# Second matrices requested by ScalarE behind its own evictions instead of by SyncE

## The chip, the core and the metric

One core of a Trainium2 chip runs the whole program. The metric is the device time of one execution in microseconds; the median of a few executions counts. TensorE multiplies matrices into PSUM, ScalarE (ACT in the rows) and VectorE (DVE) read PSUM and write SBUF, GpSimd (POOL) does little here. SyncE (SP) computes nothing: it waits on semaphores and requests transfers. ScalarE can request transfers too, from a queue of its own.

## The reference

One decoder layer for 256 prompt tokens and 8 decode tokens (264 columns). First a mixer (projections, gated linear attention, a recurrent branch, output projection, layer norm), then a mixture of 32 experts of which each token uses four. All is float32. The part that matters here:

```
hgu = x[tokens of e] @ moe_w_gu[e] + moe_b_gu[e]      # 1024 x 2048
gate, up = min(hgu[:, :1024], 7), clip(hgu[:, 1024:], -7, 7)
act = (up + 1) * gate * sigmoid(1.702 * gate)
out = act @ moe_w_down[e] + moe_b_down[e]             # 1024 x 1024
y[tokens of e] += weight * out
```

The first matrix of an expert (gate and up) has 8 MB, the second (down) 4 MB. All 32 experts' weights, some 400 MB, have to be read from memory once.

## The kernel before

**Loop.** After the mixer come the experts in order, 64 token slots each, two experts (an even and an odd one) to a turn of the loop. `moe_loops` writes the same loop for each engine: turns 1 to 4, then a middle part `amid` on TensorE (some transposes and small products, no expert weights), then turns 5 to 14, with the last turn (experts 30 and 31) and the first (0 and 1) written out. A branch that would run more passes isn't taken with these inputs. On each engine the program is in order.

**TensorE, per expert n.** up(n): the gate and up products, 32 for each quarter of the first matrix (L1013, or L954 and L965 for experts 0 and 1), each block adds 1 to `gu_used`. Then small work while VectorE and ScalarE form the activation. Then down(n) (`down`, L934), each of 8 blocks adds 1 to `dn_used`. In the last turn (`last_pair`) the order is up(30), up(31), down(30), down(31); the last one takes its blocks by columns (L1123), and sums, layer norm and output follow.

**Buffers.** The first matrix has one buffer, `gu_w`, of four quarters (each 2 MB, two blocks): expert n+1's quarter can be requested when expert n's has been used. The second matrices have two: `dn_w` for even experts (two halves of 2 MB) and `dn_odd`, three pieces in `arena`, for odd ones (2, 1 and 1 MB). So expert n+2's second matrix can be requested when down(n) is done. In front of the last layer norm its parameters are loaded into gu_w (L540).

**Who requests.** Everything is requested by SyncE in one order (L419 for gu_w, L428 for dn_w, L438 for dn_odd): for each n the four quarters of the first matrix, each behind a wait for `gu_used`, and behind them the second matrix of the same n, behind waits for `dn_used`. At the end the order is gu(30), gu(31), dn(30), dn(31), the last 2 MB of dn(31) as four pieces of 512 KB with half the columns each (L536).

**ScalarE, per expert.** Sigmoid (L1329), the turned activation (L1334), for odd experts the gathered tokens of the next turn (L1317), and `output_rows` (L1348): it waits for all 8 blocks of down(n) and copies the products from PSUM.

Of the kernel before, what the change touches and what calls it, by code (L numbers as in the profile page):

```python
# [22 lines left out]
P = 128  # L23
D = 1024
NB = D // P
# [9 lines left out]
E = 32  # L35
SPLITS = 3
CAP = 64
PAIRS = E // 2
# [43 lines left out]
def build(nc, xT, w_in, w_branch, w_o, gla_w_a2, rg_w_a, rg_w_x, state_gla, pack, b_gu, ln2_g, ln2_b,  # L82
# [34 lines left out]
    with ExitStack() as ctx:  # L117
# [12 lines left out]
        dn_w = sb("dn_w", [P, NB, D])  # L130
# [61 lines left out]
        dn_odd = [blocks(slot(5, 0, 4 * D), 4), blocks(slot(3, 0, 2 * D), 2), blocks(slot(0, 0, 2 * D), 2)]  # L192
# [4 lines left out]
        HF = F // 2  # L197
# [129 lines left out]
        dn_even_in = [sem(f"dn_even_in{q}") for q in range(NB // 4)]  # L327
        dn_odd_in = [sem(f"dn_odd_in{i}") for i in range(3)]
# [3 lines left out]
        gu_used, dn_used = sem("gu_used"), sem("dn_used")  # L332
# [52 lines left out]
        def moe_loops(eng, body, amid=None, last=PAIRS - 1):  # L385
# [18 lines left out]
                body(rest + pair, pair)  # L404
            return rest + last

        block = ctx.enter_context(nc.Block())


        @block.sync  # L410
        def _(sp):
# [7 lines left out]
                sp.dma_start(gu_w[:, 2 * k:2 * k + 2, :], w_gu[0, bass.ds(e, 1), 2 * k * P:(2 * k + 2) * P, :]  # L419
                             .rearrange("e (p a) n -> (e p) a n", a=2)).then_inc(gu_in[k], 16)  # L420

            def down_rows(e, q):

                return w_down[0, bass.ds(e, 1), 4 * q * P:(4 * q + 4) * P, :].rearrange("e (p a) n -> (e p) a n", a=4)

            def load_even(q, e):

                sp.dma_start(dn_w[:, 4 * q:4 * q + 4, :], down_rows(e, q)).then_inc(dn_even_in[q], 16)  # L428

            def load_first(i):  # L430

                own = slice(i % 2 * 2, i % 2 * 2 + 2)
                sp.dma_start(dn_w[:, 2 * i:2 * i + 2, :], down_rows(0, i // 2)[:, own, :]).then_inc(dn_even_in[i // 2], 16)

            def load_odd(i, e):

                rows = (down_rows(e, 0), down_rows(e, 1)[:, 0:2, :], down_rows(e, 1)[:, 2:4, :])[i]
                sp.dma_start(dn_odd[i], rows).then_inc(dn_odd_in[i], 16)  # L438

            def load_one(half):  # L440

# [45 lines left out]
            for i in range(len(tiles) - 4, len(tiles)):  # L487
                sp.wait_ge(w_lo, 2 * i + 2)
                load_first(i % 4)
                if i == len(tiles) - 4:  # L490
                    wait_drained(sp, f"b0{NB - 1}")
                    load_odd(1, 1)
                    wait_filled(sp, f"b0{NB - 1}")
                    load_gu(3, 0)
            for p in range(SPLITS):
# [2 lines left out]
            wait_drained(sp, f"wo{NB - 1}")  # L498
            load_one(1)
            sp.wait_ge(lgt_full, 1)  # L500
            load_odd(2, 1)

            def next_gu(n, e):

                for k in range(NB // 2):
                    sp.wait_ge(gu_used, n * NB + 2 * k + 2 - NB)
                    load_two(k, e)

            def next_dn(n, e, odd):

                for i, used in enumerate((4, 6, 8) if odd else (4, 8)):
                    sp.wait_ge(dn_used, n * NB + used - 2 * NB)
                    (load_odd if odd else load_even)(i, e)

            def body(it, pair):
                for j in range(2):
                    e = j if pair is PAIRS - 1 else pair * 2 + 2 + j
                    next_gu(it * 2 + 2 + j, e)
                    next_dn(it * 2 + 2 + j, e, j)

            next_gu(1, 1)
            next_gu(2, 2)
            next_dn(2, 2, 0)
            next_dn(3, 3, 1)
            next_gu(3, 3)
            n = moe_loops(sp, body, last=PAIRS - 2) * 2 + 2
            for j in range(2):
                next_gu(n + j, E - 2 + j)
            next_dn(n, E - 2, 0)
            sp.wait_ge(dn_used, n * NB + 4 - NB)  # L530
            load_odd(0, E - 1)
            sp.wait_ge(dn_used, n * NB)
            for s in range(2):
                for i in range(2):
                    cols = slice(s * HF, (s + 1) * HF)
                    sp.dma_start(dn_odd[1 + i][:, :, cols], down_rows(E - 1, 1)[:, 2 * i:2 * i + 2, cols]  # L536
                                 ).then_inc(dn_cols_in[s][i], 16)
            sp.wait_ge(gu_used, (n + 1) * NB + 1)
            for i, row in enumerate((ln2_g, ln2_b)):
                sp.dma_start(ln2[:, i, :], row.partition_broadcast(P).rearrange("p a e -> p (a e)")).then_inc(ln2_in, 16)  # L540
# [593 lines left out]
        def _(sc):  # L1134
# [196 lines left out]
            def turned_act(n, act_rows=act_t):  # L1331

                sc.wait_ge(act_tr, n + 1)
                nc.scalar.copy(act_rows, ACTT.rearrange("p (c s) -> p c s", c=4)).then_inc(actt_ready, 1)  # L1334
# [9 lines left out]
            def output_rows(n, j):  # L1344

                sc.wait_ge(dn_used, n * NB + NB)
                for s in range(2):
                    last = nc.scalar.copy(eo[j * CAP:(j + 1) * CAP, s * HF:(s + 1) * HF], DOWN[s * CAP:(s + 1) * CAP, :])  # L1348
                last.then_inc(eo_ready, 1)

            def body(it, pair):
                for j in range(2):
                    n = it * 2 + j
                    sigmoid(n)
                    turned_act(n)
                    if j == 1:
                        gathered(it)
                    sc.wait_ge(scat_done, it * 5)
                    output_rows(n, j)

            for n in range(2):
                sigmoid(n)
                if n:
                    output_rows(0, 0)
                turned_act(n)
            gathered(0)
            output_rows(1, 1)
            it = moe_loops(sc, body)
            n = it * 2
            sigmoid(n)  # L1370
            turned_act(n)
# [650 lines left out]
```

## Time and profile before

| what | value |
|---|---|
| median of three executions | 1224.27 us (1224.22 to 1224.64) |
| the profiled execution: time, span | 1224.64 us, 1222.9 us |
| TensorE busy | 96% of the span |
| transfers | 457 MB, 374 GB/s over the span |
| loop over the experts | from about 290 us to the end |

Busy shares say little here: products are pipelined, so TensorE counts as busy while it is fed slowly. The GB/s by slice and the landing times of single transfers say whether the transfers stand still, and the chain says who waits for whom.

### The profile page before, as it was taken

To read this page: it belongs to the slowest core of one execution; us is meant where nothing else is said; L and a number is where in the kernel's file an instruction comes from. 1 tells how busy PE (TensorE), PEld (TensorE's weight loads), DVE (VectorE), ACT (ScalarE), POOL (GpSimd) and SP (SyncE) were. 2 spreads that over 40 slices of the span, in tenths; PEclk is the share of its full clock that TensorE was granted. 3 is DMA by queue.
4 is the path that set the end of the run, shared out by engine and by line. 5 is a ranking of instruction groups with operands and counts; after the bars stand their busy time and mean duration, and the time that the engine had idled before them with its cause. 6 is when DMAs were issued, how large, how long until landed. Compare 5 with 4: busy or idle time off the path is not lost.

```text
span 1222.9 us, 16586 instructions
## 1 busy us (share of the span) xinstructions
PE 1172.2 (96%) x6732; PEld 645.4 (53%) x6732; DVE 392.2 (32%) x717; ACT 280.0 (23%) x505; POOL 23.2 (2%) x47
## 2 busy tenths in 40 slices
PE   9999999999999999999999998999999999999996
PEld 8999789995434343435343443444343434343432
DVE  5888588753221212123212130311212121212114
ACT  5686454433111110101010101111011101010101
POOL 1000011001000000000000000000000000000000
PEclk9999999999999999998999999999999999999998
DMA  9736477976999999999999999999999999999995
GB/s 284 243 116 195 147 243 259 360 287 263 425 427 406 421 429 427 430 424 430 395 430 427 429 427 427 426 428 428 428 427 429 427 428 429 428 427 428 428 428 211
DMA packets 76829, 456.97 MB, mean 374 GB/s; under 512 B 5920, under 2 KB 44944, under 8 KB 49296
## 3 DMA queue, kind: packets, MB, share of 16 engines
q1 hardware_dynamic: 73888, 447.04, 89.6%
q0 software_dynamic: 2832, 9.28, 2.4%
q8 instruction: 31, 0.51, 0.2%
q14 instruction: 14, 0.11, 0.0%
q10 hardware_dynamic: 64, 0.03, 0.0%
HBM read 450.38 MB, written 5.95 MB: 373 GB/s over the span
## 4 chain that ended last, share of the span: by engine, by line
PE 67%; DMA 21%; DVE 7%; issue 3%; ACT 1%; SPq 0%; DVEq 0%; ACTq 0%
PE pool L1013 26%; DMA gu_w<-in_moe_w_gu 21%; PE pool L934 12%; PE pool L653 5%; PE pool L654 5%; PE pool L655 5%; PE ub L884 3%; DVE Sg L1840 2%; PE pool L915 1%; PE pool L954 1%; PE ob L965 1%; DVE arena L1837 1%; PE ob L1026 1%; ACT wh L1144 1%; PE ub L1026 1%
## 5 line engine op out<-in xcount | busy, mean ns | idle before, releaser
L1013 PE MATMUL pool<-gu_w,arena 128*64 128x512 f32 x1920 | 423.7, 596 | 13.9 <-DMA gu_w<-in_moe_w_gu 13.9
L1013 PEld LDWEIGHTS pool<-gu_w,arena 128*64 128x64 f32 x1920 | 137.7, 138 | 288.3 <-issue 255.0
L1830 DVE TENSOR_SCALAR arena<-pool 128x512 f32<-128x512 f32 x31 | 21.4, 692 | 605.9 <-PE pool L1013 601.1
L653 PE MATMUL pool<-xh,wh 128*128 128x264 f32 x568 | 164.0, 289 | 1.6 <-DVE arena L1427 0.6
L655 PE MATMUL pool<-xh,wl 128*128 128x264 f32 x568 | 161.0, 283 | 0.0
L1329 ACT ACTIVATE arena<-arena 128x512 f32<-128x512 f32 x32 | 20.2, 630 | 468.9 <-DVE arena L1830 468.9
L934 PE MATMUL pool<-dn_w,arena 128*64 128x512 f32 x512 | 113.6, 596 | 0.9 <-DVE arena L1830 0.9
L653 PEld LDWEIGHTS pool<-xh,wh 128*128 128x128 f32 x568 | 107.1, 188 | 8.5 <-issue 4.5
L654 PE MATMUL pool<-xl_most,wh 128*128 128x264 f32 x385 | 109.3, 284 | 0.0
L655 PEld LDWEIGHTS pool<-xh,wl 128*128 128x128 f32 x568 | 106.6, 188 | 0.0
L934 PE MATMUL pool<-arena 128*64 128x512 f32 x480 | 106.3, 595 | 0.0
L884 PEld LDWEIGHTS ub<-x_in,arena 128*128 128x128 f32 (+1 forms) x768 | 95.2, 195 | 19.0 <-issue 15.0
L884 PE MATMUL ub<-x_in,arena 128*128 128x128 f32 (+1 forms) x768 | 105.1, 289 | 0.0
L1407 DVE TENSOR_TENSOR wl<-dn_w,wh 128x1024 fp32r<-128x1024 f32 x72 | 87.8, 1223 | 47.3 <-ACT wh L1144 47.2
L1144 ACT CAST wh<-dn_w 128x1024 fp32r<-128x1024 f32 x72 | 75.4, 1047 | 37.9 <-PE pool L655 31.5
L1348 ACT COPY x_in<-pool 64x512 f32<-64x512 f32 x60 | 34.8, 579 | 212.6 <-PE pool L934 212.2
L934 PEld LDWEIGHTS pool<-dn_w,arena 128*64 128x64 f32 x512 | 35.4, 137 | 70.7 <-issue 70.7
L654 PEld LDWEIGHTS pool<-xl_most,wh 128*128 128x128 f32 x385 | 72.5, 188 | 0.0
L934 PEld LDWEIGHTS pool<-arena 128*64 128x64 f32 x480 | 33.2, 137 | 60.3 <-issue 59.9
L1317 ACT ACTIVATE arena<-ub,consts 128x128 f32<-128x128 f32 x124 | 46.7, 460 | 26.7 <-PE ub L884 26.7
L1334 ACT COPY arena<-pool 128x512 f32<-128x512 f32 x32 | 18.7, 585 | 84.3 <-PE pool L915 84.3
L654 PE MATMUL pool<-xl,wh 128*128 128x264 f32 x128 | 36.3, 283 | 0.0
(336 smaller groups left out, 861.9 us busy)
## 6 DMA issues: line engine op xcount, KB each, us to landing
gu_w<-in_moe_w_gu SPq DMA_DIRECT2D x124, 2048.0 KB, 19.4
dn_w<-in_moe_w_down SPq DMA_DIRECT2D x30, 2048.0 KB, 28.4
arena<-in_moe_w_down SPq DMA_DIRECT2D x32, 1024.0 KB, 26.7
arena<-in_moe_w_down SPq DMA_DIRECT2D x15, 2048.0 KB, 26.1
dn_w<-in_w_in SPq DMA_DIRECT2D x24, 1024.0 KB, 5.4
dn_w<-in_w_branch SPq DMA_DIRECT2D x8, 1024.0 KB, 5.4
gu_w<-in_moe_w_gu SPq DMA_DIRECT2D x8, 1024.0 KB, 8.4
gu_w<-in_state_gla POOLq DMA_DIRECT2D x8, 512.0 KB, 6.8
```

The lines of the kernel that those rows point to most:

```text
L653: mm(bank(name)[:, 0:T], h[:, k, :], high, start=(k == 0), stop=False)
L654: mm(bank(name)[:, 0:T], h[:, k, :], low, start=False, stop=False)
L655: last = mm(bank(name)[:, 0:T], l[:, k, :], high, start=False, stop=(k == NB - 1))
L884: last = mm(GATH[:, half, c * P:(c + 1) * P], ytok[0:rows, t, n // 2 * 2 * P + n % 2:(n // 2 + 1) * 2 * P:2], pick[0:rows, t, :], start=(t ...
L934: last = mm(out[s * CAP:(s + 1) * CAP, :], act_rows[:, k % 4, k // 4 * CAP:(k // 4 + 1) * CAP], block[:, s * HF:(s + 1) * HF], start=(k == ...
L1013: last = mm(out, xg[:, k, j * CAP:(j + 1) * CAP], gu_w[:, k, cols], start=False, stop=(k == NB - 1))
L1026: last = mm((SCAT, SCAT2)[d % 2][:, x, 0:T], eo[:, (2 * d + x) * P:(2 * d + x + 1) * P], swT, start=True, stop=True)
L1144: nc.scalar.copy(wh[p % SPLITS][:, :, :], raw_block(p)).then_inc(w_hi, 1)
L1317: return a(xg[:, n, :], view, ACT.Identity, bias=con("ln1_b2")[:, n:n + 1], scale=con("ln1_g2")[:, n:n + 1])
L1348: last = nc.scalar.copy(eo[j * CAP:(j + 1) * CAP, s * HF:(s + 1) * HF], DOWN[s * CAP:(s + 1) * CAP, :])
L1407: tt(wl[p % SPLITS][:, :, :], raw_block(p), wh[p % SPLITS][:, :, :], ALU.subtract).then_inc(w_lo, 1)
L1840: tt(act_s.rearrange("s (a p) -> s a p", a=4), tbuf.rearrange("s (p a) -> s a p", a=4), sbuf_.rearrange("s (p a) -> s a p", a=4), ALU.mult ...
```

## The change

SyncE requests first matrices only. ScalarE requests the second matrix of expert n+2 right behind `output_rows(n)`, the copy that proves the buffer free; it needs no wait of its own for that. What is transferred, and into which buffers, stays the same. The last 2 MB of dn(31) are requested by ScalarE in the same four pieces. The helpers move to a place where both engines can use them.

```diff
+        def down_rows(e, q):
+
+            return w_down[0, bass.ds(e, 1), 4 * q * P:(4 * q + 4) * P, :].rearrange("e (p a) n -> (e p) a n", a=4)
+
+        def load_even(eng, q, e):
+
+            eng.dma_start(dn_w[:, 4 * q:4 * q + 4, :], down_rows(e, q)).then_inc(dn_even_in[q], 16)
+
+        def load_odd(eng, i, e):
+
+            rows = (down_rows(e, 0), down_rows(e, 1)[:, 0:2, :], down_rows(e, 1)[:, 2:4, :])[i]
+            eng.dma_start(dn_odd[i], rows).then_inc(dn_odd_in[i], 16)
...
@@ SyncE
-            def next_dn(n, e, odd):
-
-                for i, used in enumerate((4, 6, 8) if odd else (4, 8)):
-                    sp.wait_ge(dn_used, n * NB + used - 2 * NB)
-                    (load_odd if odd else load_even)(i, e)
-
             def body(it, pair):
                 for j in range(2):
-                    e = j if pair is PAIRS - 1 else pair * 2 + 2 + j
-                    next_gu(it * 2 + 2 + j, e)
-                    next_dn(it * 2 + 2 + j, e, j)
-
-            next_gu(1, 1)
-            next_gu(2, 2)
-            next_dn(2, 2, 0)
-            next_dn(3, 3, 1)
-            next_gu(3, 3)
+                    next_gu(it * 2 + 2 + j, j if pair is PAIRS - 1 else pair * 2 + 2 + j)
+
+            for e in (1, 2, 3):
+                next_gu(e, e)
             n = moe_loops(sp, body, last=PAIRS - 2) * 2 + 2
             for j in range(2):
                 next_gu(n + j, E - 2 + j)
-            next_dn(n, E - 2, 0)
-            sp.wait_ge(dn_used, n * NB + 4 - NB)
-            load_odd(0, E - 1)
-            sp.wait_ge(dn_used, n * NB)
-            for s in range(2):
-                for i in range(2):
-                    cols = slice(s * HF, (s + 1) * HF)
-                    sp.dma_start(dn_odd[1 + i][:, :, cols], down_rows(E - 1, 1)[:, 2 * i:2 * i + 2, cols]
-                                 ).then_inc(dn_cols_in[s][i], 16)
...
@@ ScalarE
-            def body(it, pair):
+            def next_dn(e, odd):
+
+                for i in range(3 if odd else 2):
+                    (load_odd if odd else load_even)(sc, i, e)
+
+            def body(it, pair, before_last=False):
...
                     output_rows(n, j)
+                    if before_last and j == 1:
+                        load_odd(sc, 0, E - 1)
+                        for s in range(2):
+                            for i in range(2):
+                                cols = slice(s * HF, (s + 1) * HF)
+                                sc.dma_start(dn_odd[1 + i][:, :, cols], down_rows(E - 1, 1)[:, 2 * i:2 * i + 2, cols]
+                                             ).then_inc(dn_cols_in[s][i], 16)
+                    else:
+                        next_dn(j if pair is PAIRS - 1 else pair * 2 + 2 + j, j)
...
                 if n:
                     output_rows(0, 0)
+                    next_dn(2, 0)
                 turned_act(n)
             gathered(0)
             output_rows(1, 1)
-            it = moe_loops(sc, body)
+            next_dn(3, 1)
+            it = moe_loops(sc, body, last=PAIRS - 2)
+            body(it, PAIRS - 2, before_last=True)
+            it = it + 1
```

SyncE in the loop before, from the last quarter of an even expert's first matrix over its second matrix to the next expert (an ISA row is a wait on a semaphore or the like):

```order
L419 DMA gu_w<-in_moe_w_gu 128x4096
L512 REGISTER_ALU
L428 ISA
L428 DMA dn_w<-in_moe_w_down 128x4096
L512 REGISTER_ALU
L428 ISA
L428 DMA dn_w<-in_moe_w_down 128x4096
L506 ISA
L419 ISA
L419 DMA gu_w<-in_moe_w_gu 128x4096
```

The same place of the changed kernel (L432 there is L419 here):

```order
L432 DMA gu_w<-in_moe_w_gu 128x4096
L506 ISA
L432 ISA
L432 DMA gu_w<-in_moe_w_gu 128x4096
L506 REGISTER_ALU
```

Nothing stands between two first matrices any more. ScalarE in the same loop before, from an even expert's eviction (L1348) to the odd one's sigmoid:

```order
L1346 ISA
L1348 COPY x_in<-pool 64x512 x2
L1328 REGISTER_ALU
L1329 ACTIVATE arena<-arena 128x512
L1334 COPY arena<-pool 128x512
```

And changed (L1328 there is L1348 here, L1309 is L1329):

```order
L1326 ISA
L1328 COPY x_in<-pool 64x512 x2
L413 ISA
L413 DMA dn_w<-in_moe_w_down 128x4096
L413 ISA
L413 DMA dn_w<-in_moe_w_down 128x4096
L1308 REGISTER_ALU
L1309 ACTIVATE arena<-arena 128x512
```

The two requests stand behind the copy and before the next sigmoid. ScalarE of the changed kernel from the eviction of expert 29 on, the last requests:

```order
L1328 COPY x_in<-pool 64x512 x2
L418 DMA arena<-in_moe_w_down 128x4096
L1350 DMA arena<-in_moe_w_down 128x2x512 x4
L1308 ISA
L1309 ACTIVATE arena<-arena 128x512
```

These five stood last in SyncE's order, behind gu(31) and dn(30); now they stand in front of the sigmoid of expert 30.

## Rows read from the trace of the kernel before

**Rows 1.** The page: GB/s in 40 slices, and the chain's shares by line

```profile
GB/s 284 243 116 195 147 243 259 360 287 263 425 427 406 421 429 427 430 424 430 395 430 427 429 427 427 426 428 428 428 427 429 427 428 429 428 427 428 428 428 211
...
PE pool L1013 26%; DMA gu_w<-in_moe_w_gu 21%; PE pool L934 12%; PE pool L653 5%; PE pool L654 5%; PE pool L655 5%; PE ub L884 3%; DVE Sg L1840 2%; PE pool L915 1%; PE pool L954 1%; PE ob L965 1%; DVE arena L1837 1%; PE ob L1026 1%; ACT wh L1144 1%; PE ub L1026 1%
```

**Rows 2.** Chain of work: start us, us, what, in the second half

```profile
860.76 13.95 PE pool L1013 x64
874.85 25.49 DMA gu_w<-in_moe_w_gu
...
1165.07 3.68 PE pool L1013 x16
...
1184.17 7.04 PE pool L1013 x32
```

**Rows 3.** The page's group of the gate and up products, with idle time before

```profile
L1013 PE MATMUL pool<-gu_w,arena 128*64 128x512 f32 x1920 | 423.7, 596 | 13.9 <-DMA gu_w<-in_moe_w_gu 13.9
```

**Rows 4.** Windows: busy us (count) by engine, clock granted, DMA share, GB/s

```profile
580.00:590.00 10.00, 10.00 (x48) 3.52 (x46) 0.00 (x0) 0.00 (x0) 0.00 (x0) 0.98 0.87 334
747.60:751.00 3.40, 3.13 (x10) 1.27 (x12) 0.00 (x0) 0.00 (x0) 0.00 (x0) 0.50 1.02 426
860.00:1160.00 300.00, 282.71 (x1409) 120.58 (x1407) 51.77 (x85) 39.44 (x82) 0.00 (x0) 1.00 1.01 428
```

**Rows 5.** DMA issues: count, KB each, median us to landing

```profile
gu_w<-in_moe_w_gu SPq DMA_DIRECT2D x124, 2048.0 KB, 19.4
dn_w<-in_moe_w_down SPq DMA_DIRECT2D x30, 2048.0 KB, 28.4
...
arena<-in_moe_w_down SPq DMA_DIRECT2D x4, 512.0 KB, 30.5
```

**Rows 6.** L419 from 357 to 374 us: two issues, and us to landing

```profile
L419 SPq DMA_DIRECT2D gu_w<-in_moe_w_gu x2: 328/340/353, 357.2 to 373.7; - x2
...
DMA to landing us min/median/max: 9.8/14.7/19.6
```

**Rows 7.** L419 at 523.4 us: expert 9's last quarter

```profile
L419 SPq DMA_DIRECT2D gu_w<-in_moe_w_gu x1: 333/333/333, 523.4 to 523.4; - x1
...
DMA to landing us min/median/max: 21.8/21.8/21.8
```

**Rows 8.** L428 at 550.7 and 551.3 us: expert 10's second matrix

```profile
L428 SPq DMA_DIRECT2D dn_w<-in_moe_w_down x2: 332/332/333, 550.7 to 551.3; - x2
...
DMA to landing us min/median/max: 28.8/31.0/33.1
```

**Rows 9.** L419 at 582.5 us: expert 11's first quarter

```profile
L419 SPq DMA_DIRECT2D gu_w<-in_moe_w_gu x1: 333/333/333, 582.5 to 582.5; - x1
...
DMA to landing us min/median/max: 7.7/7.7/7.7
```

**Rows 10.** L536: the last four pieces of expert 31's second matrix

```profile
L536 SPq DMA_DIRECT2D arena<-in_moe_w_down x4: 424/3372/8530, 1170.6 to 1177.9; - x4
...
DMA to landing us min/median/max: 26.8/30.5/31.8
```

**Rows 11.** Chain of work around the middle of the loop

```profile
536.19 13.76 PE pool L1013 x64
...
557.44 7.02 PE pool L934 x32
...
577.23 15.37 PE pool L1013 x64
...
598.48 7.02 PE pool L934 x32
```

**Rows 12.** Timeline of ScalarE: start us, us, instruction, idle before and releaser

```profile
1153.87 1.17 ACT L1348 COPY x_in<-pool 64x512 f32<-64x512 f32 x2 [5.89 <-PE pool L934]
1169.50 0.64 ACT L1329 ACTIVATE arena<-arena 128x512 f32<-128x512 f32 x1 [14.46 <-DVE arena L1830]
```

**Rows 13.** Timeline of TensorE at its longest idle time in the loop

```profile
747.87 1.07 PE L943 MATMUL pool<-arena,oh 96*64 96x512 bf16 x4 [3.37 <-issue]
```

More of the change, by code:

```diff
@@ L420, in load_two @@
                              .rearrange("e (p a) n -> (e p) a n", a=2)).then_inc(gu_in[k], 16)
[L422 to L428, printed above, removed]
             def load_first(i):
@@ L433, in load_first @@
                 sp.dma_start(dn_w[:, 2 * i:2 * i + 2, :], down_rows(0, i // 2)[:, own, :]).then_inc(dn_even_in[i // 2], 16)
-            def load_odd(i, e):
-                rows = (down_rows(e, 0), down_rows(e, 1)[:, 0:2, :], down_rows(e, 1)[:, 2:4, :])[i]
-                sp.dma_start(dn_odd[i], rows).then_inc(dn_odd_in[i], 16)
             def load_one(half):
@@ L491, in _ @@
                     wait_drained(sp, f"b0{NB - 1}")
-                    load_odd(1, 1)
+                    load_odd(sp, 1, 1)
                     wait_filled(sp, f"b0{NB - 1}")
@@ L500, in _ @@
             sp.wait_ge(lgt_full, 1)
-            load_odd(2, 1)
+            load_odd(sp, 2, 1)
             def next_gu(n, e):
```

## The prediction

> **What bounds the kernel now.** I read the page's slices and chain first, then the chain in order of time, then the landing times of single transfers. From slice 11 on, with a dip in slice 20, the transfers run at some 428 GB/s, and the chain consists mostly of expert products and of waits for first matrices [rows 1]. So two things compete in the loop, and they take turns. Up to 860 us the chain is TensorE's work; from 875 us each step of it is a transfer into gu_w, 25.5 us from request to landing, with a last block of products behind it [rows 2]. TensorE as a whole stood still for only 13.9 us on gu_w [rows 3]: the backlog of requests was used up just there.
>
> The price of a unit: a transfer of 2048 KB is 2.097 MB, and at the 428 GB/s of the stretch 860 to 1160 us it takes 4.90 us [rows 4, 5]. An expert is six such units (four of gu_w, two of second matrices), 29.4 us. TensorE alone needs less: its products for experts 9 and 11 start at 536.2 and 605.5 us (the latter is where the down products of 10 end, 598.48 + 7.02), which is 69.3 us with the middle part of about 12.8 us between (564.5 to 577.2, where nothing frees a weight buffer) [rows 11]; that leaves 28 us per expert. Transfers are the bound in the long run. In such a kernel the time is set by three things: the holes in the transfers, what work stands behind the last landing, and the order in which the bytes land.
>
> **The change part by part.** Call the second matrix of expert n dn(n), the first one gu(n).
>
> *The requests themselves.* 77 issues (30 for even experts, 42 and 5 for odd ones) leave SyncE and go to ScalarE, each 0.33 us (the durations in [rows 6, 8]), two or three behind each eviction, with register work between them some 1.5 us. ScalarE's next work behind an eviction came after 14.46 us idle [rows 12]: cost 0. Only the last group, five requests, could stand longer: the four short pieces held SyncE for 15.7 us together (424 + 2 x 3372 + 8530 ns) [rows 10]. Held as long, ScalarE would be some 2 us beyond that idle time, beside a TensorE that waits for gu(31). I take 0; without that cover it costs about 2.
>
> *The holes that it fills.* The last unit of gu(3) lands at 357.2 + 19.6 = 376.8 us, the first of gu(4) at 373.7 + 9.8 = 383.5 [rows 6]: 6.7 apart, a hole of 1.8 us. In between dn(4) could have moved: expert 2's down products were over, but SyncE stood at gu(4). dn(10) lands at 551.3 + 33.1 = 584.4, gu(11)'s first at 582.5 + 7.7 = 590.2 [rows 8, 9]: a hole of 0.9. The rate in that window is 334 GB/s [rows 4]. With dn(4) and dn(11) requested earlier both close: -2.7 us.
>
> *The order.* Before, dn(n+2) is requested behind all of gu(n+2), and so lands behind it. Now it is requested when down(n) is evicted, before up(n+1) begins and so before any of gu(n+2) is requested. All second matrices move one expert forward in the stream, though they are not needed sooner. gu, whose buffer is single and which is always needed next, moves back by two units, 9.8 us.
>
> How the two queues share is what no row shows, since before only SyncE's queue has a backlog. Bounds: dn in front of everything that still waits, or only its own two units' place. For gu(9), whose last quarter lands at 523.4 + 21.8 = 545.2 us [rows 7]: minus the 1.8 of the first hole, plus 9.8 for dn(9), plus from 0 to 9.8 for dn(10), requested while gu(9) is under way. That is 553.2 to 563.0; I take the middle, 558.1, as two queues that take turns would give. TensorE wants this quarter at 536.2 + 13.8 - 3.4 = 546.5 (a quarter of the products is 13.76 / 4) [rows 11]. The stall ahead of the middle part is w = 11.6 us, between 6.7 and 16.5.
>
> That stall alone costs nothing while the transfers go on. But at the middle part they cannot: everything requested through dn(11) and gu(11) has been moved when the next request comes. Without a hole dn(12)'s first unit would land at 584.4 - 1.8 + 9.8 (dn(11)) + 19.6 (gu(11)) + 4.9 = 616.9. It is requested only when down(10) is evicted: down(10) ends at 598.48 + 7.02 + w, the eviction takes 1.17 [rows 12], and a request into an empty queue lands 7.7 later [rows 9]: 614.4 + w. The new idle time of the transfers is thus w - 2.5 = 9.1 us, between 4.2 and 14.0.
>
> *The end.* The last piece of dn(31) lands at 1177.9 + 26.8 = 1204.7 us [rows 10]. The end of the stream becomes 1204.7 - 2.7 + 9.1 = 1211.1. What lands last is no longer dn(31) but gu(31): dn(31) is requested at the eviction of expert 29, gu(31) only as up(30) is consumed. gu(31)'s last quarter lands at 1211.1, or up to 4.9 us earlier if the four short pieces (2 MB together) fall behind it: I take 1208.7. TensorE is there by then: before, it began this quarter 22.6 us after the last of gu(30) landed (1184.17 + 3.5 - 1165.07) [rows 2], and gu(31) needs at least four units, 19.6 us, plus what is left of dn(31) (with nothing left, TensorE would be the later one, by 3.0). The quarter is done at 1208.7 + 3.5 = 1212.2, before at 1184.17 + 7.04 = 1191.2 [rows 2]. Everything behind it (activation, the last down products, sums, normalisation, 31.7 us) stands in the same order, with its weights landed by 1211.1. The span goes from 1222.9 to about 1243.9: +21.0, namely 6.4 for the later end of the stream and 14.6 because the up products of the last expert, not its down products, now follow the last landing. The profiled execution took 1224.64 us, 1.7 above its span; the median is 1224.27. I put the sum on the median: 1245.
>
> The Trainium skill ("DMA: Bandwidth & Descriptors", section "Issuing engines are not separate DMA queues") says that transfers of different issuing engines run on the same 16 DMA engines and that a second issuer saves only issue time. By it alone the sum would be 0 and the time 1224; the sum above agrees that no bandwidth is gained, but charges the order. The same page ("Queues, rings and completion order") has each engine take turns between queues packet by packet; that would let dn(10) pass into a busy stream, as in the sum, and would leave the short pieces behind gu(31). No row here shows either.
>
> **The rivals.**
> - *Only the end moves.* If dn hardly delays gu until the middle part (w of 2.5 or less), no new idle time arises: stream end 1202.0, gu(31) at 1199.6, its products done at 1203.1, +11.9: 1236. For it: a busy first queue may let little of the second in. Against it: dn(9) is in the second queue before gu(9) is requested at all.
> - *Second matrices go first wherever they meet.* w = 16.5, idle 14.0, stream end 1216.0 with gu(31) last: its products are done at 1219.5, +28.3: 1253. On top may come the clock: after 3.37 us without products [rows 13] it was granted at 0.50 for the 3.4 us from 747.6 [rows 4], that is 1.2 GHz instead of 2.4, which costs up to 1.7 us a time. Stalls of 4 to 5 us ahead of the middle part, two or three, could add 5 to w.
> - *Faster.* The two holes close, and the order is free because gu is served as if dn were not there: 1224.3 - 2.7 = 1221.6. It decides if gu(n+2) lands as early as before. The first queue would have to be preferred throughout, and dn still be in time. For it: the stretch up to 860 us has a lead. Against: gu(9) has 1.3 us of slack (545.2 against 546.5), less than one unit.
> - *No change.* The transfers carry the same bytes in the same total time and the end hides the order: 1224. Against it: at the end a whole block of up products and the activation come behind the last bytes.
>
> **How the numbers follow.** The likeliest case, 1240 to 1250 (its own range), has 0.52. Only the end, 1231 to 1240: 0.18. Second matrices first, or the clock, 1250 to 1262: 0.15. A small loss, 1227 to 1231, by half-shared effects: 0.03. Faster: 0.07. Unchanged: 0.05. The range 1231 to 1256 leaves out the small loss, faster, unchanged and a part of the third case. Faster by over 0.2% (2.4 us, about what can be told from no change) 0.07, within it 0.05, slower 0.88.
>
> **What would show it.** In the profile after: a second hardware queue carrying some 125 MB; the chain reaching gu_w waits well before 860 us; stalls of the gate and up products on gu_w of several us at odd experts before the middle part, some 12 us in all; a rate between 590 and 625 us lower than that of slice 20 before, 395 GB/s [rows 1]; the last quarter of gu(31) landing within 5 us of the last piece of dn(31), up products of expert 31 ending near 1212. The prediction is wrong if gu(31) lands near 1185, if the transfers' rate with two queues differs from 428 GB/s by even 1% (9 us over the loop), or if ScalarE is held by its requests.

## The result, and the profile after

The changed kernel takes 1252.72 us (four runs, 1249.67 to 1254.24) against 1224.34 us of the kernel before: 2.2% slower, the ratio of the two sets of runs is put at 1.0221 with a 95% interval of 1.0209 to 1.0233 (the quotient of the medians is 1.0232). Between the medians that is +28.4 us, where 1245 was forecast with a range of 1231 to 1256. The profiled execution has a span of 1250.2 us and a time of 1251.89.

The page of the changed kernel: GB/s in 40 slices, the two hardware queues (packets, MB, share of 16 engines), the chain by line.

```profile
GB/s 288 229 133 172 167 239 273 325 320 273 429 419 428 427 418 429 428 429 401 285 425 429 429 427 424 421 426 430 426 430 424 428 428 428 413 429 428 428 402 35
...
q1 hardware_dynamic: 62288, 321.20, 63.8%
q10 hardware_dynamic: 11664, 125.87, 24.2%
...
DMA gu_w<-in_moe_w_gu 27%; PE pool L993 24%; PE pool L914 10%; PE pool L633 5%; PE pool L634 5%; PE pool L635 5%; PE ub L864 3%; DVE Sg L1838 1%; PE pool L934 1%; PE ob L945 1%; PE pool L895 1%; DVE arena L1835 1%; ACT wh L1124 1%; PE pool L1103 1%; PE ob L1006 1%
```

Against [rows 1] the dip in the middle of the loop is deeper (slice 20: 285 GB/s, before 395), and the second queue moved 126 MB. The chain has 27% of waits on first matrices, before 21%.

The same stretches in windows, the kernel before first (columns: stretch, its length, busy us (count) of PE, PEld, DVE, ACT, POOL, granted clock, DMA share, GB/s).

```profile
292.00:345.00 53.00, 52.50 (x281) 23.63 (x279) 10.39 (x23) 8.64 (x17) 0.00 (x0) 1.00 0.97 401
345.00:560.00 215.00, 211.88 (x1071) 93.56 (x1069) 41.40 (x68) 29.47 (x62) 0.00 (x0) 1.00 1.00 424
560.00:640.00 80.00, 78.24 (x372) 35.61 (x370) 18.09 (x34) 8.81 (x18) 0.00 (x0) 0.94 0.99 416
640.00:1180.00 540.00, 515.47 (x2585) 222.57 (x2583) 96.77 (x159) 70.13 (x146) 0.00 (x0) 1.00 1.01 428
```

The changed kernel, with the 7 us behind its longest stall:

```profile
292.00:345.00 53.00, 52.49 (x281) 23.62 (x278) 10.40 (x23) 9.40 (x20) 0.00 (x0) 1.00 0.95 393
345.00:560.00 215.00, 201.99 (x995) 85.21 (x990) 37.84 (x62) 25.72 (x53) 0.00 (x0) 0.99 1.01 425
559.00:565.80 6.80, 5.83 (x14) 1.71 (x16) 0.00 (x0) 0.00 (x0) 0.00 (x0) 0.50 1.01 429
560.00:640.00 80.00, 78.16 (x364) 37.53 (x365) 21.29 (x39) 8.49 (x18) 0.00 (x0) 0.90 0.88 362
640.00:1180.00 540.00, 510.02 (x2528) 221.91 (x2528) 93.64 (x154) 72.20 (x153) 0.00 (x0) 0.98 1.01 426
```

What a stretch lacks to 428 GB/s is time in which the transfers stood still: from 560 to 640 us it was (428 - 416) / 428 x 80 = 2.2 us and is 12.3 us now. From 345 to 560 us it was 2.0 and is 1.5; from 292 to 345 us 3.3, now 4.3; from 640 to 1180 us 0, now 2.5.

Where TensorE waits for the last quarter of gu(9), in the chain of the changed kernel (start us, us, what):

```profile
532.45 27.48 DMA gu_w<-in_moe_w_gu
...
559.97 6.55 PE pool L993 x16
```

It lands at 559.9 us, before at 545.2 [rows 7], and the 16 products behind it take 6.55 us instead of 3.4, since the clock of the window from 559 us is 0.50. The end of the chain's waits in the changed kernel:

```profile
1135.37 26.51 DMA gu_w<-in_moe_w_gu
...
1161.92 5.38 PE pool L993 x16
...
1211.44 7.04 PE pool L993 x32
```

The last stall on a weight is at gu(29); behind it TensorE waits for no transfer to the end. Before, gu(29) landed at 1135.6 and the last such stall was at gu(30), at 1165.07 [rows 2]:

```profile
1110.10 25.49 DMA gu_w<-in_moe_w_gu
```

So the changed kernel comes out of its last stall with one expert more still ahead of it. The last quarter of gu(31) (issued at 1196.0) and the four last pieces of dn(31), from request to landing:

```profile
L432 SPq DMA_DIRECT2D gu_w<-in_moe_w_gu x1: 328/328/328, 1196.0 to 1196.0; - x1
...
DMA to landing us min/median/max: 18.7/18.7/18.7
```

```profile
L1350 ACTq DMA_DIRECT2D arena<-in_moe_w_down x4: 451/494/1406, 1182.3 to 1183.8; - x4
...
DMA to landing us min/median/max: 21.9/33.8/36.1
```

gu(31) lands at 1214.7, when the products of its second half (1211.44 + 7.04 / 2 = 1215.0) want it. dn(31) is complete at 1183.8 + 36.1 = 1219.9, before at 1204.7 [rows 10]. The up products of expert 31 end at 1218.5, before at 1191.2 [rows 2]: +27.3, and so is the span.

### The profile page after: what moved, and what is told of

It is laid out like the page before. It is cut to its first block, busy times and chain, and to the rows that moved or that the text cites. A ratio compares the mean times of both kernels' runs of the same rounds, so it can differ in the third digit from the quotient of the medians.

```text
span 1250.2 us, 16512 instructions
## 1 busy us (share of the span) xinstructions
PE 1183.3 (95%) x6732; PEld 649.4 (52%) x6732; DVE 392.1 (31%) x717; ACT 280.0 (22%) x505; POOL 23.3 (2%) x47
## 3 DMA queue, kind: packets, MB, share of 16 engines
q10 hardware_dynamic: 11664, 125.87, 24.2%
## 4 chain that ended last, share of the span: by engine, by line
PE 63%; DMA 28%; DVE 6%; issue 3%; ACT 1%; SPq 0%; DVEq 0%; ACTq 0%
DMA gu_w<-in_moe_w_gu 27%; PE pool L993 24%; PE pool L914 10%; PE pool L633 5%; PE pool L634 5%; PE pool L635 5%; PE ub L864 3%; DVE Sg L1838 1%; PE pool L934 1%; PE ob L945 1%; PE pool L895 1%; DVE arena L1835 1%; ACT wh L1124 1%; PE pool L1103 1%; PE ob L1006 1%
## 5 line engine op out<-in xcount | busy, mean ns | idle before, releaser
L993 PE MATMUL pool<-gu_w,arena 128*64 128x512 f32 x1920 | 434.1, 609 | 29.4 <-DMA gu_w<-in_moe_w_gu 29.4
L993 PEld LDWEIGHTS pool<-gu_w,arena 128*64 128x64 f32 x1920 | 140.7, 140 | 309.9 <-issue 265.6
L1309 ACT ACTIVATE arena<-arena 128x512 f32<-128x512 f32 x32 | 20.2, 630 | 494.9 <-DVE arena L1828 494.9
L1328 ACT COPY x_in<-pool 64x512 f32<-64x512 f32 x60 | 34.8, 579 | 212.6 <-PE pool L914 212.2
L914 PEld LDWEIGHTS pool<-dn_w,arena 128*64 128x64 f32 x512 | 35.4, 137 | 70.7 <-issue 70.7
```

Source lines behind the costliest of these rows:

```text
L914: last = mm(out[s * CAP:(s + 1) * CAP, :], act_rows[:, k % 4, k // 4 * CAP:(k // 4 + 1) * CAP], block[:, s * HF:(s + 1) * HF], start=(k == ...
L993: last = mm(out, xg[:, k, j * CAP:(j + 1) * CAP], gu_w[:, k, cols], start=False, stop=(k == NB - 1))
L1309: a(sbuf_, gbuf, ACT.Sigmoid, scale=SWISH).then_inc(sig_done, 1)
```

## The experiments

The theory: the position of the second matrices in the stream of transfers decides. In front of gu they make TensorE late; the lateness costs where the stream runs out of requests (middle part) and where gu(31) stands behind everything (end). Rivals: the second queue costs by itself (sharing, or rate), ScalarE's issuing costs, or only one of the two places does. Times are medians; each run has a kernel before beside it (median 1224.99, 1225.62 or 1225.26 us), and differences are to that one. The comments in the diffs are added here.

**One queue, the order of the changed kernel.** ScalarE requests nothing.

```diff
             def body(it, pair):
                 for j in range(2):
-                    next_gu(it * 2 + 2 + j, j if pair is PAIRS - 1 else pair * 2 + 2 + j)
+                    e = j if pair is PAIRS - 1 else pair * 2 + 2 + j
+                    next_dn(it * 2 + 2 + j, e, j)      # waits for all 8 blocks of the expert two before
+                    next_gu(it * 2 + 2 + j, e)
...
+            next_dn(n, E - 2, 0)                       # end: dn(30), gu(30), dn(31), gu(31)
```

> The order of the changed kernel (second matrix of n+2 requested when all down products of n are done, ahead of the first matrix of n+2), but all of it by SyncE in its one queue. If the position in the stream is the cause: slower than before, gu(9)'s last quarter lands two units (9.8 us) later than 545.2 less the closed hole of 1.8, w = 6.7, idle time of the transfers in the middle 4.2, end some 18 us later: 1243. The 10 us that then remain to the 1252.7 of the changed kernel would be the sharing of two queues and the clock behind longer stalls. If instead the second queue or ScalarE's issuing is the cause: 1222 to 1226.

Measured: 1243.52 us, ratio 1.0156 (1.0141 to 1.0172). The chain at gu(9), and the middle stretch in a window:

```profile
528.18 25.56 DMA gu_w<-in_moe_w_gu
...
553.78 3.68 PE pool L1012 x16
```

```profile
560.00:640.00 80.00, 78.25 (x393) 37.93 (x393) 19.19 (x36) 11.54 (x26) 0.00 (x0) 0.96 0.99 414
```

gu(9) lands at 553.7 (expected 545.2 - 1.8 + 9.8 = 553.2), without a slow clock behind it (3.68 us for the 16 products), and the middle loses hardly more than before (414 GB/s, 0.4 us more, where I had put 4.2). The expected 1243 came true by another sum than mine. The last quarter of gu(31):

```profile
L432 SPq DMA_DIRECT2D gu_w<-in_moe_w_gu x1: 328/328/328, 1178.6 to 1178.6; - x1
...
DMA to landing us min/median/max: 26.1/26.1/26.1
```

1178.6 + 26.1 = 1204.7: the stream ends at the time of before [rows 10], but with gu(31) instead of dn(31). That alone is +17 us of span (1240.2 against 1222.9). So 18.5 of the 28.4 us come with no second queue and no request by ScalarE. Of the other 9.9, the middle accounts for about all: 362 GB/s there with two queues, 414 with one, are 9.7 us.

**The changed kernel with the old end.** dn(30) and dn(31) by SyncE, behind gu(31); for dn(31) its lines are those of the kernel before.

```diff
             for j in range(2):
                 next_gu(n + j, E - 2 + j)
+            sp.wait_ge(dn_used, n * NB - NB)
+            for q in range(2):
+                load_even(sp, q, E - 2)
...
```

> The changed kernel, but the second matrices of experts 30 and 31 are requested by SyncE at the very end, behind gu(31), as before. By my sum, in which the last landing (gu(31)) sets the end, this gives back some 14 us: 1238. By the trace of the changed kernel the last stall on a first matrix is at gu(29) (landing at 1161.9) and TensorE works without a wait behind it; then only what dn(30) took from gu(29) comes back, some 4 us: 1248.

Measured: 1242.60 us (1240.13 to 1246.01), ratio 1.0149 (1.0128 to 1.0170). Windows of the middle and of the place where the order changes:

```profile
560.00:640.00 80.00, 78.26 (x397) 38.94 (x395) 21.66 (x40) 11.78 (x26) 0.00 (x0) 0.96 0.93 386
1150.00:1180.00 30.00, 29.93 (x163) 14.13 (x161) 3.58 (x6) 5.28 (x12) 0.00 (x0) 1.00 0.80 329
```

Between my two numbers, and the trace says why neither path set the end. TensorE's last wait for a first matrix is at gu(28), which lands at 1125.4:

```profile
1098.74 26.66 DMA gu_w<-in_moe_w_gu
...
1125.44 3.68 PE pool L1004 x16
```

Behind it TensorE has 113 us of work without a wait for a weight. From 1150 to 1180 us the transfers carry 329 GB/s, a hole of 6.9 us: gu(31) can't be requested until gu(30) is used, and nothing else is in a queue. But TensorE doesn't wait for what comes behind this hole, so it costs nothing here. Nor are the 10.1 us between the medians all due to the end. In the two profiled executions TensorE ends up(28) at 1129.1 here and at 1135.2 in the changed kernel (1121.46 + 13.76), 6.1 of their 11.5 us, before the first request that differs. Up to there the two kernels are alike; this execution's loop began 1.0 us earlier, its stall at gu(9) was shorter (3.17 us without products, there 4.47) and the clock did not fall behind it, and its middle lost 7.9 us instead of 12.3. By these two executions the old end gives back about 5 us, which is near my second number (4), not my first (14).

**Only the second half changed.** SyncE requests everything as before in turns 0 to 4, ScalarE the second matrices from turn 5 on.

```diff
+                    if first_half[0]:                  # SyncE, turns 0 to 4
+                        next_dn(it * 2 + 2 + j, e, j)
...
-                    else:
+                    elif not first_half[0]:            # ScalarE, from turn 5
                         next_dn(j if pair is PAIRS - 1 else pair * 2 + 2 + j, j)
```

> Requests of second matrices by SyncE as before up to the middle part (turns 0 to 4), by ScalarE as in the changed kernel from turn 5 on. If the loss is the sum of an empty stretch in the middle (stall before it) and of the order at the end: the 560 to 640 us stretch is as before (416 GB/s), and only the order remains, some 2.5 units of second matrices in front of gu(29), 12 us: 1237. If all of the loss came from the empty stretch: 1225. If two queues cost rate all along: under 426 GB/s from 640 to 1180 us and over 1240.

Measured: 1241.81 us, ratio 1.0128 (1.0112 to 1.0143), +16.8 us. Windows of the middle and of the second half:

```profile
560.00:640.00 80.00, 78.22 (x382) 35.19 (x378) 18.10 (x34) 8.83 (x18) 0.00 (x0) 0.96 1.00 422
640.00:1180.00 540.00, 506.01 (x2493) 218.85 (x2491) 93.17 (x153) 69.02 (x144) 0.00 (x0) 0.98 1.00 426
```

The middle is whole (422 GB/s) and the rate behind it nearly so: 426 instead of 428 GB/s is 2.5 us over this stretch, the most that a loss of rate can explain. The rest is the order: gu(31) lands last and TensorE waits for it until 1204.6. The loss of the second half stands by itself, 16.8 us where 12 were expected.

**Only the first half changed**, the complement (the diff is against the previous kernel).

```diff
-                    if first_half[0]:
+                    if not first_half[0]:              # SyncE, from turn 5
                         next_dn(it * 2 + 2 + j, e, j)
...
+                    if first_half[0]:                  # ScalarE, turns 1 to 4
+                        next_dn(pair * 2 + 2 + j, j)
```

> The complement of the kernel in which only the second half was changed: ScalarE requests the second matrices in turns 0 to 4 (experts 2 to 11), SyncE in its old order from turn 5 to the end. If the stall before the middle part and the empty transfers in it are a loss of their own: gu(9) lands near 560, the stretch 560 to 640 us carries some 360 GB/s, the last piece of dn(31) lands 9 to 11 us later than 1204.7, the end follows 18 us behind it: 1233 to 1236. If the loss in the middle is made up later because the transfers had a lead: 1224 to 1227.

Measured: 1236.54 us, ratio 1.0088 (1.0071 to 1.0105), +11.3 us. The middle in a window:

```profile
560.00:640.00 80.00, 74.44 (x353) 34.61 (x354) 20.43 (x39) 8.30 (x17) 0.00 (x0) 0.91 0.85 347
```

347 GB/s: 15.1 us stand still (in this execution, at 1240.57 us the longest of its four; its loop began 3.6 us later than the one before). gu(9) lands at 563.8. 11.3 + 16.8 = 28.1, the changed kernel has 28.4: within the spread of the runs (up to 6 us in one kernel) the two halves account for it and they add.

**ScalarE's queue, the old moments.** ScalarE requests dn(n+1) behind the sigmoid of n, when all of gu(n+1) is requested (the calls behind `output_rows` go).

```diff
                     sigmoid(n)
+                    if j:
+                        next_dn(0 if pair is PAIRS - 1 else pair * 2 + 2, 0)
+                    elif not first:
+                        next_dn(pair * 2 + 1, 1)
```

> ScalarE requests the second matrices from its own queue, but behind the sigmoid of the next expert, so at the moments at which SyncE requested them before (all of the first matrix of the same expert is requested by then). If only the moment decides: 1224 to 1227 (dn(3) is 14 us later than before, a hole of about 2). If the second queue moves dn forward by itself, because it takes turns with the first matrices that wait: gu(9) lands up to 9.8 us later than 545.2, the stall before the middle part is 5 to 8 us, and gu(29) lands some 10 to 14 us later than 1135.6: 1235 to 1240.

Measured: 1247.21 us, ratio 1.0177 (1.0155 to 1.0199). The middle in a window:

```profile
560.00:640.00 80.00, 78.25 (x386) 39.12 (x387) 20.71 (x39) 11.55 (x26) 0.00 (x0) 0.94 0.89 373
```

It is 22 us slower. The moments are those of before for dn(4) to dn(29) and for dn(31), but not for dn(3) and not, as I had overlooked, for dn(30): it is requested at 1158.6 us, ahead of all of gu(31), where before it stood behind it (1169.2 against 1168.8). That puts two units, 9.8 us, in front of gu(31), for which TensorE waits last here (1210.7). So the 22 us are not the second queue's alone. What the second queue does by itself stands where the order of requests is that of before, at dn(8), requested 0.7 us behind the last quarter of gu(8):

```profile
499.57 27.35 DMA gu_w<-in_moe_w_gu
```

```profile
L413 ACTq DMA_DIRECT2D dn_w<-in_moe_w_down x2: 339/339/339, 500.3 to 500.8; - x2
...
DMA to landing us min/median/max: 13.9/18.5/23.2
```

Both halves of dn(8) land (514.2 and 524.0) before the quarter of gu(8) that was requested ahead of them (526.9). So a request in the second queue does not wait behind what the first has; it moves forward by itself. TensorE waits at gu(8), which before it did not, and in the middle 373 GB/s mean that 8 us more than before stand still. My 1235 to 1240 was too low: I had counted the place in the stream but no hole in the middle behind the stall, and dn(30) not at all.

**Small pieces.** The changed kernel, each second matrix by half rows, in pieces of 2 KB.

```diff
-            eng.dma_start(dn_w[:, 4 * q:4 * q + 4, :], down_rows(e, q)).then_inc(dn_even_in[q], 16)
+            for s in range(2):
+                cols = slice(s * HF, (s + 1) * HF)
+                eng.dma_start(dn_w[:, 4 * q:4 * q + 4, cols], down_rows(e, q)[:, :, cols]).then_inc(dn_even_in[q], 16)
```

> The changed kernel, each second matrix requested by half rows (pieces of 2 KB instead of 16 or 8 KB, twice the requests). If the two queues take turns piece by piece, the second matrices get about a ninth of the rate while first matrices wait: a request of 1 MB takes 20 us or more in company, gu(9) lands near 550 instead of 559.9, the stretch from 560 to 640 us loses less, and the end is some 3 to 8 us earlier than the 1252.7 of the changed kernel: 1247. If they share by bytes: landings and time as in the changed kernel, 1250 to 1254.

Measured: 1336.37 us; its runs spread from 1308.40 to 1339.93, so there is no ratio. Neither number came. Timeline of ScalarE (ACTq is its sequencer, which issues):

```profile
499.61 26.28 ACTq L415 DMA_DIRECT2D dn_w<-in_moe_w_down  x3
525.93 0.63 ACT L1313 ACTIVATE arena<-arena 128x512 f32<-128x512 f32 x1 [26.05 <-issue]
```

Three requests hold ScalarE for 26.3 us, 23.8 of them in the third. The sigmoid behind them had its input at 513.1 us, when VectorE was done:

```profile
512.45 0.69 DVE L1832 TENSOR_SCALAR arena<-pool 128x512 f32<-128x512 f32 x1 [18.88 <-PE pool L997]
```

It starts at 525.9, so the requests made it 12.8 us late. Even the fastest run is 83 us slower than the kernel before. The experiment says little on the order, since another mechanism took over: ScalarE is held by its own requests when their pieces are many. That was the rival that I had priced at 2 us for the changed kernel.

**One queue, early second matrices, old end.** As the first experiment, but the end is gu(30), gu(31), dn(30), dn(31) (the requests of dn(31) move behind dn(30)).

```diff
-            next_dn(n, E - 2, 0)
             next_gu(n, E - 2)
             next_gu(n + 1, E - 1)
+            next_dn(n, E - 2, 0)
...
```

> The one-queue kernel (second matrices early, SyncE alone), but at the end gu(30), gu(31), dn(30), dn(31) as before. If the early position costs nothing as long as the end is in the old order: ahead of gu(30) stand the same bytes as before, and the two holes are closed: 1221.6. If the lead has to be given back where the order changes (gu(31) can't be requested until gu(30) is used, and nothing else is in the queue; in the kernel with the second queue and the old end that was a hole of 6.9 us): 1228.

Measured: 1235.94 us, ratio 1.0085 (1.0068 to 1.0101), later than both numbers. A window of the place where the order changes back:

```profile
1150.00:1180.00 30.00, 29.92 (x163) 14.13 (x161) 3.58 (x6) 5.29 (x12) 0.00 (x0) 1.00 0.80 330
```

330 GB/s, the same hole of 6.9 us as with two queues. But it isn't the hole that costs: TensorE's last wait for a first matrix is in front of it, at gu(29), which lands at 1148.7, 13.1 us later than before. Of these, 9.8 are dn(29), which now stands ahead of gu(29), and 2.4 the loop of this execution, which began later than the one before. The same bytes stand ahead of gu(30), as I had said, but TensorE was late one expert earlier.

**The same, mixed end:** gu(30), dn(30), gu(31), dn(31).

```diff
             next_gu(n, E - 2)
+            next_dn(n, E - 2, 0)
             next_gu(n + 1, E - 1)
-            next_dn(n, E - 2, 0)
```

> As the last one, but the end is gu(30), dn(30), gu(31), dn(31), so that the queue never runs dry. The stream ends 2.7 us earlier than before (1202.0), gu(31) lands two units in front of that (1192.2), its products are done at 1195.7 instead of 1191.2: 1229. If what stands behind the last landing alone set the end (dn(31) is last, as before): 1221.6.

Measured: 1234.41 us, ratio 1.0082 (1.0062 to 1.0101). The last quarter of gu(31):

```profile
L432 SPq DMA_DIRECT2D gu_w<-in_moe_w_gu x1: 327/327/327, 1178.3 to 1178.3; - x1
...
DMA to landing us min/median/max: 16.5/16.5/16.5
```

There is no hole (429 GB/s from 1150 to 1180 us), and gu(31) has landed at 1194.8. Of the kernel before the same quarter of gu(31):

```profile
L419 SPq DMA_DIRECT2D gu_w<-in_moe_w_gu x1: 328/328/328, 1168.8 to 1168.8; - x1
...
DMA to landing us min/median/max: 15.8/15.8/15.8
```

gu(31) lands at 1184.6 before, at 1194.8 here and at 1204.7 in the one-queue kernel, and the spans are 1222.9, 1232.4 and 1240.2. It looks as if two units in front of gu(31) cost 8 to 10 us each time. The trace says otherwise. Here TensorE wants that quarter only at 1197.2 (1193.69 + 3.5) and doesn't wait for it. Its last wait is for gu(29):

```profile
1120.25 25.58 DMA gu_w<-in_moe_w_gu
```

gu(29) lands at 1145.8, 10.2 us later than before, and behind it TensorE works without a wait for a weight. Both of my numbers had looked at the wrong landing. Only in the one-queue kernel is it gu(31).

**Two swaps in the kernel before.** Second matrices go forward only where the transfers stood still: dn(4) ahead of gu(4), dn(11) ahead of gu(11), all by SyncE.

```diff
+            def first_turn():
+                next_dn(4, 4, 0)
+                next_gu(4, 4)
+                next_gu(5, 5)
+                next_dn(5, 5, 1)
+
+            def middle_turn():
+                next_gu(10, 10)
+                next_dn(10, 10, 0)
+                next_dn(11, 11, 1)
+                next_gu(11, 11)
```

> The kernel before, SyncE alone, with two requests moved to where the transfers stood still: dn(4) ahead of gu(4), and dn(11) ahead of gu(11) (before the middle part's end). If the holes of 1.8 and 0.9 us are lost time of a stream that is the bound: 2.7 us faster, 1221.6. If moving a second matrix forward costs by itself, or holes don't matter: 1224 or more.

Measured: 1222.80 us (11 runs) against 1224.99 (15 runs), ratio 0.9983 (0.9974 to 0.9992), 2.2 us faster. Windows of the two stretches:

```profile
345.00:560.00 215.00, 211.85 (x1070) 93.51 (x1068) 41.41 (x68) 29.52 (x62) 0.00 (x0) 1.00 1.01 426
560.00:640.00 80.00, 78.33 (x372) 35.46 (x370) 18.08 (x34) 8.83 (x18) 0.00 (x0) 0.94 1.00 423
```

426 and 423 GB/s, before 424 and 416: 1.0 and 1.3 us less stand still. It is the version that beats both, by little.

**What sets the end in each kernel.** The last wait of TensorE for a first matrix, from the chain of each profiled execution (us; the start is that of the products behind the wait):

| kernel | last wait for | its products start | span | from there to the end |
|---|---|---|---|---|
| before | gu(30) | 1165.1 | 1222.9 | 57.8 |
| two swaps | gu(30) | 1163.2 | 1221.1 | 57.9 |
| only the first half | gu(30) | 1181.0 | 1238.8 | 57.8 |
| one queue, mixed end | gu(29) | 1145.9 | 1232.4 | 86.5 |
| one queue, old end | gu(29) | 1148.8 | 1235.3 | 86.5 |
| changed | gu(29) | 1161.9 | 1250.2 | 88.3 |
| changed, old end | gu(28) | 1125.4 | 1238.7 | 113.3 |
| one queue | gu(31) | 1204.8 | 1240.2 | 35.4 |
| only the second half | gu(31) | 1204.6 | 1240.0 | 35.4 |
| ScalarE's queue, old moments | gu(31) | 1210.7 | 1246.1 | 35.4 |

What is left behind a given first matrix is the same in all kernels (the changed one has 1.7 us more, for the half clock behind its stall: 5.38 us for 16 products instead of 3.68). So each first matrix gives a bound, its landing plus TensorE's work behind it, and the latest of these bounds is the end.

## Why the prediction was right

The direction, its reason and the range held; the likeliest value was 7.7 us too low, outside its own range of 1240 to 1250. The path to the end was another than I had it, and that it gave nearly the same number was luck (below, *The end*). The span was forecast at 1243.9 and is 1250.2. Three terms of the sum for the stream were too small: the holes (by 3.2 us), the rate in the second half (2.5, not in the sum), the middle (1.0).

*Requests by ScalarE cost 0.* Right. Timeline of ScalarE at the last and largest group of requests:

```profile
1182.46 0.58 ACT L1328 COPY x_in<-pool 64x512 f32<-64x512 f32 x1
1182.74 2.45 ACTq L1350 DMA_DIRECT2D arena<-in_moe_w_down  x3
1196.77 0.63 ACT L1309 ACTIVATE arena<-arena 128x512 f32<-128x512 f32 x1 [13.72 <-DVE arena L1828]
```

The four requests take 2.8 us together (451 + 2 x 494 + 1406 ns), and ScalarE was idle for 13.7 us before its next work. It was not held as SyncE had been (15.7 us for the same four [rows 10]); probably its queue held less, which no run tests.

*The holes that it fills, -2.7.* They gave nothing. By the windows the stretch 345 to 560 us gained 0.5 us, not 1.8, and the one before lost 1.0: dn(3) is now requested when all of expert 1's down products are done, no longer piece by piece. The two swaps show that the holes as such are worth 2.2.

*gu(9) lands at 558.1.* Right: 559.9, in an execution whose loop began 1.2 us later. The two parts are apart now: one queue gives 553.7, and dn(10), which takes turns with gu(9), the rest.

*The stall, w = 11.6.* Too small. The first request behind the middle part comes at 599.0 us, before at 582.5 [rows 9]: w is 16.5, of which 1.2 is the later start and 3.1 the slow clock behind the stall (6.55 us for 16 products). I had named this clock as part of a rival and left it out of the sum.

*New idle time in the middle, 9.1.* It is 10.1 by the windows (12.3 less 2.2), and with the first half alone the whole effect is 11.3. The rule w - 2.5 would have given 12.8 for w less the start's 1.2; where the other 2 to 3 us are is not settled.

*The end, +14.6.* I had TensorE wait for the last landing of gu(31). That is what the one-queue kernel and the second half alone do (until 1204.8 and 1204.6 us), and they show that path; with the second half alone it is worth up to 16.8. The changed kernel doesn't wait there. Its last wait is at gu(29), 1161.9, which dn(29) and dn(30) hold back; the 88.3 us of work behind it end at 1250.2. gu(31) lands at 1214.7, 0.3 us before it is wanted; by its path the span would have been 1214.7 + 35.4 = 1250.1. The two bounds happen to meet, so a sum along only one of them came close. The wait for gu(31) itself did not come. Nor did 14 us come back with the old end: the traces give about 5, since there the bound by gu(28) sets the end.

*The signs.* The second queue with 125.87 MB, waits on gu_w well before 860 us (from 385), and the rate from 590 to 625 us (291 GB/s) came as said. The up products of expert 31 ended at 1218.5, not near 1212, and gu(31) landed 5.2 us before the last piece of dn(31), not within 5.

*Rivals.* "Only the end moves" is what the one-queue kernel is: 1243.5, where I had priced 1236, because gu(31) is there the very last and the holes gave little. "Second matrices first" at 1253 has the right number for a part of its reason (the clock), but dn does not go first: the queues take turns. "No change" and "faster" fell. The Trainium skill ("DMA: Bandwidth & Descriptors", section "Issuing engines are not separate DMA queues") says that transfers of different issuing engines run on the same 16 DMA engines and that a second issuer saves only issue time. That no bandwidth is gained the traces bear out: 428 GB/s from 640 to 1180 us with one queue, and 426 with two. That issue time is all that changes they don't: the order of landing changed, and it cost 28.4 us.

## What to carry to other kernels

In a loop that the transfers bound, a transfer that is requested earlier than it is needed is not free: it stands in front of one that is needed now and moves its landing. To forecast the end, take for each transfer its landing plus the work that stands behind it, and the latest of these sums, not only the last landing. Put the request that has the least work behind it last, and move requests forward only where the trace shows that the transfers stand still (here worth 2.2 us, where moving all of them cost 28.4). A hole in the transfers costs only if somebody waits for what comes behind it (6.9 us late in the loop cost nothing). A second queue also lets its requests pass those already waiting in the first, so moving a request to another engine is a change of order even if the moment stays.

## What the hardware showed that I had not expected

**Two queues take turns by pieces, not by bytes.** Requests and landings of ScalarE's queue in the changed kernel while first matrices (pieces of 16 KB) wait in the other: dn(10) in pieces of 16 KB, then dn(9), whose second and third request have pieces of 8 KB.

```profile
L413 ACTq DMA_DIRECT2D dn_w<-in_moe_w_down x2: 339/340/340, 545.4 to 545.9; - x2
...
DMA to landing us min/median/max: 14.1/18.7/23.3
```

```profile
L418 ACTq DMA_DIRECT2D arena<-in_moe_w_down x3: 339/339/340, 517.8 to 518.8; - x3
...
DMA to landing us min/median/max: 13.9/20.8/27.6
```

Even: 2 MB in 545.9 + 23.3 - 545.4 - 14.1 = 9.7 us, twice the 4.9 of a unit alone. Odd: 1 MB in 518.3 + 20.8 to 518.8 + 27.6, 7.3 us: a third of 428 GB/s would be 7.35. The first two column requests of dn(31), pieces of 2 KB:

```profile
L1350 ACTq DMA_DIRECT2D arena<-in_moe_w_down x2: 451/474/497, 1182.3 to 1182.7; - x2
...
DMA to landing us min/median/max: 21.9/27.0/32.2
```

512 KB in 1182.7 + 32.2 - 1182.3 - 21.9 = 10.7 us, where a ninth of 428 GB/s would be 11.0. So in these three cases the queue with smaller pieces gets less, and its neighbour more. The Trainium skill ("DMA: Bandwidth & Descriptors", section "Queues, rings and completion order") says that each DMA engine takes packets of several descriptors from the rows in turn; the rates here agree with turns of an equal number of pieces. The run that was to test it (small pieces) was overtaken by another effect, so it rests on these three rates.

**An engine can be held by its own requests.** With pieces of 2 KB ScalarE stood 26 us in three issues, though a request otherwise costs it 0.34 us. The size of the pieces alone doesn't do it: in the same run three requests of the same kind took 2.1 us at 444 us. What has to wait in the queue for it no run here shows.
